# Moving the first row transfers, the counting row and the first gate loads in a two-layer expert-retrieval kernel

## The edit

The eight first row transfers move from the start of the gate-matrix block to the start of the expert block. The counting row gets a place of its own and is loaded at the end of retrieval, once the last query weights have been split. Before the last gate store is issued, SyncE issues the first two gate loads: five of the six token blocks from DRAM, the sixth straight from `gmat` in SBUF, and also the first v block, which has a buffer of its own. The remaining three v blocks, and all later loads, wait for the last store as before. The memset of `y` moves from the start of the expert block to the point after the dot products. The load of the next layer's first weights waits for the last `hidden`.

```diff
+    gmat, = place(88608, ("gmat", [P, 2, NKEYS, GB], F32))
+    stage, hot1, hot2 = place(154656, ...
+    iota, = place(178720, ("iota", [P, NKEYS], F32))
+    v_first, = place(24576, ("v_first", [P, D], F32))
...
                 for j in range(3, 2 * RH):
                     load_wq(j)
+                sp.wait_ge(wq_split, 2 * RH - 1)
+                sp.dma_start(iota[:, :], a["iota"]).then_inc(e_load, 16)
...
-                sp.dma_start(iota[:, :], a["iota"]).then_inc(e_load, 16)
                 for j in range(4):
                     sp.dma_start(u_raw[:, j, :, :], a["u"][l, j]).then_inc(u_in[j], 16)
...
+                def store(i, b):
+                    sp.wait_ge(gm_taken, i * (2 * quads) + (b + 1) * quads + 8)
+                    if b == 1 and isinstance(i, int):
+                        sp.wait_ge(gm_stored[0], 16 * turns + 16)
+                        sp.wait_ge(staged, turns + 1)
+                        for q in range(2):
+                            blocks = slice(4 * q, 4 * q + 4)
+                            sp.dma_start(gt[:, q, 0:NB - 1, :, :].rearrange("p b k t -> p b (k t)"),
+                                         gates_dram[0:NB - 1, :, 4 * q * GB:4 * (q + 1) * GB].rearrange("b p n -> p b n")
+                                         ).then_inc(g_in[q], 16)
+                            sp.dma_start(gt[:, q, NB - 1, :, :], gmat[:, 0, blocks, :]).then_inc(g_own, 16)
+                        sp.dma_start(v_first[:, :], a["v"][l, 0]).then_inc(v_in[0], 16)
+                    sp.dma_start(gates_dram[i * 2 + b], gmat[:, 1 - b, :, :].rearrange("p a b -> p (a b)")).then_inc(gm_stored[b], 16)
...
             @block.gpsimd
             def _(pool):
-                for n in range(RING):
-                    gather(pool, n)
                 for s in mixer_sems:
                     pool.sem_clear(s)
...
                 sp.wait_ge(gm_stored[1], 16 * (NB // 2) + 16)
-                load_g(0, 0)
-                for b in range(4):
+                for b in range(1, 4):
                     load_v(0, b)
-                load_g(0, 1)
...
+                sp.wait_ge(hid_psum, NKEYS + 2)
                 sp.dma_start(w_raw[0], a["w_first"][l]).then_inc(w_first, 16)
...
             @block.gpsimd
             def _(pool):
+                for n in range(RING):
+                    gather(pool, n)
                 for j in range(NKEYS):
...
                 low_u(0, 0)
                 low_u(0, 1)
-                link(dve.memset(y[:, :, :], 0.0))
+                dve.wait_ge(g_own, 32)
...
+                dve.wait_ge(gm_stored[1], 16 * (NB // 2) + 16)
+                link(dve.memset(y[:, :, :], 0.0))
                 dve.wait_ge(dots_act, 1)
```

More of the change, by code:

```diff
@@ L309, in build_program @@
     picked_rows, u_raw = place(39456, ("picked_rows", [P, RING, D], F32), ("u_raw", [P, 4, KD, P], F32))
[L310 to L316, removed]
+    gmat, = place(88608, ("gmat", [P, 2, NKEYS, GB], F32))
+    stage, hot1, hot2 = place(154656, ("stage", [P, 3, 2 * GB], F32), ("hot1", [P, HOTS, 4, NKEYS], F32),
+                              ("hot2", [P, HOTS, 4, NKEYS], F32))
+    iota, = place(178720, ("iota", [P, NKEYS], F32))
+    v_first, = place(24576, ("v_first", [P, D], F32))
+    y, v_rest = place(88608, ("y", [P, GT, D], F32), ("v_rest", [P, 3, D], F32))
+    gt, v_hi, v_lo, a_hi, a_lo, dots, dots_now, u_hi = place(
+        121376, ("gt", [P, 2, NB, 4, GB], F32), ("v_hi", [P, 2, D], F32R), ("v_lo", [P, 2, D], F32R),
+        ("a_hi", [P, 4, TD], F32R), ("a_lo", [P, 4, TD], F32R), ("dots", [P, GT, SLOTS], F32),
+        ("dots_now", [P, GT, BODY * PER // GT], F32), ("u_hi", [P, 2, KD, P], F32R))
+    u_lo, = place(171712, ("u_lo", [P, 2, KD, P], F32R))
     bwd = xn[:, :, :].rearrange("p a b -> p (a b)")[:, 0:NT * 256].rearrange("p (t e) -> p t e", t=NT)
@@ L1663, in build_program @@
     gm_stored = [K.sem(f"gm_stored{i}") for i in range(2)]
+    g_own = K.sem("g_own")
     def gather(pool, n):
@@ L1677, in _ @@
             def _(sp):
-                sp.dma_start(iota[:, :], a["iota"]).then_inc(e_load, 16)
                 for j in range(4):
                     sp.dma_start(u_raw[:, j, :, :], a["u"][l, j]).then_inc(u_in[j], 16)
[L1681 to L1685, removed]
+                def store(i, b):
[11 more added lines that the diff above has]
+                    sp.dma_start(gates_dram[i * 2 + b], gmat[:, 1 - b, :, :].rearrange("p a b -> p (a b)")).then_inc(gm_stored[b], 16)
+                with sp.Fori(0, turns - 1) as i:
+                    store(i, 0)
+                    store(i, 1)
+                store(turns - 1, 0)
+                store(turns - 1, 1)
             @block.vector
@@ L1796, in build_program, with v_raw @@
     DOTS = GT * SLOTS
+    def v_raw(b):
+        return v_first[:, :] if b % 4 == 0 else v_rest[:, b % 4 - 1, :]
     def experts(l):
@@ L1809, in load_v @@
                         sp.wait_ge(v_split, g * BODY + b - 3)
-                    sp.dma_start(v_raw[:, b % 4, :], a["v"][l, g * BODY + b]).then_inc(v_in[b % 4], 16)
+                    sp.dma_start(v_raw(b), a["v"][l, g * BODY + b]).then_inc(v_in[b % 4], 16)
                 def load_g(g, q):
-                    if q >= 2:
-                        sp.wait_ge(gated, g * BODY + 4 * q - 4)
+                    sp.wait_ge(gated, g * BODY + 4 * q - 4)
                     sp.dma_start(gt[:, q % 2, :, :, :].rearrange("p b k t -> p b (k t)"),
@@ L1891, in high_v @@
                     act.wait_ge(out_psum, g * BODY + b + 3)
-                    act.activation(v_hi[:, b % 2, :], v_raw[:, b % 4, :], ACT.Copy).then_inc(v_high, 1)
+                    act.activation(v_hi[:, b % 2, :], v_raw(b), ACT.Copy).then_inc(v_high, 1)
                 def body(g, last=False):
@@ L1951, in low_v @@
                     dve.wait_ge(v_high, g * BODY + b + 1)
-                    dve.tensor_tensor(v_lo[:, b % 2, :], v_raw[:, b % 4, :], v_hi[:, b % 2, :], ALU.subtract).then_inc(v_split, 1)
+                    dve.tensor_tensor(v_lo[:, b % 2, :], v_raw(b), v_hi[:, b % 2, :], ALU.subtract).then_inc(v_split, 1)
                 def dot(g, m):
```

## What the kernel has to compute

```python
def one(xt):                                   # 128 tokens
    q = (xt @ w_q).reshape(PEER_TOKBLOCK, PEER_HEADS, 2, half)
    s1 = jnp.einsum('thd,kd->thk', q[:, :, 0], subkeys[0])
    s2 = jnp.einsum('thd,kd->thk', q[:, :, 1], subkeys[1])
    v1, i1 = lax.top_k(s1, PEER_TOPK)
    v2, i2 = lax.top_k(s2, PEER_TOPK)
    ...
    sc, pos = lax.top_k(cand, PEER_TOPK)       # 16 of 256 per head, 8 heads
    eidx = jnp.take_along_axis(cidx, pos, axis=-1)
    g = jax.nn.softmax(sc.astype(jnp.float32), axis=-1).astype(xt.dtype)
    act = jax.nn.gelu(jnp.einsum('thkd,td->thk', jnp.take(u_tab, eidx, axis=0), xt))
    return jnp.einsum('thk,thkd->td', g * act, jnp.take(v_tab, eidx, axis=0))
```

## Baseline

| what | before |
|---|---|
| median of 3 runs | 3896.06 us (3894.3 to 3900.74) |
| profiled execution | 3908.66 us, its span 3906.7 us |
| TensorE busy | 3561.3 us, 91% of the span |
| VectorE busy | 3424.8 us, 88% |
| GpSimd busy | 2007.9 us, 51% |
| row transfers (software queue) | 536.94 MB in all, 34.7% of the DMA engines' span |
| granted TensorE clock, mean | 0.95 |

### One profiled run, no edit

The page is one execution under the profiler, slowest core; times in us unless marked ns, Lnnn a source line. Parts: engine busy times, 40 slices in busy tenths (PEclk is TensorE's granted clock), DMA queues, the critical chain, the costliest instruction groups (busy, mean ns, idle before and its releaser), DMA issues. The chain is left out here.

```text
span 3906.7 us, 60698 instructions
## 1 busy us (share of the span) xinstructions
PE 3561.3 (91%) x20300; PEld 3205.7 (82%) x20300; DVE 3424.8 (88%) x7139; ACT 1416.1 (36%) x2490; POOL 2007.9 (51%) x1556
## 2 busy tenths in 40 slices
PE   4979999489999999999977999967899999999997
PEld 4957799478999999999977678966799999999996
DVE  8965759898999999999989567798899999999998
ACT  3332332383333333333333222326633333333332
POOL 0000123586777777777600002227777777777774
PEclk9978999799999999999988789988999999999998
DMA  6610101249999999999856001103699999999996
GB/s 242 234 67 24 57 28 39 109 209 387 405 405 405 401 393 404 399 401 400 334 184 223 23 1 62 39 23 157 261 404 405 405 405 401 394 401 402 398 402 251
DMA packets 307499, 1033.73 MB, mean 265 GB/s; under 512 B 31225, under 2 KB 83257, under 8 KB 301185
## 3 DMA queue, kind: packets, MB, share of 16 engines
q0 software_dynamic: 147456, 536.94, 34.7%
q1 hardware_dynamic: 159874, 494.71, 33.4%
HBM read 977.97 MB, written 53.56 MB: 264 GB/s over the span
## 5 line engine op out<-in xcount | busy, mean ns | idle before, releaser
L1668 POOL DMA_INDIRECT picked_rows<-in_u_rows,chosen x512 | 788.7, 1540 | 338.8 <-DVE dots_now L1958 184.7
L1668 POOL DMA_INDIRECT picked_rows<-in_v_rows,chosen x512 | 813.2, 1588 | 257.0 <-DVE y L1966 137.3
L1850 PE MATMUL ps<-hd_hi,u_hi 128*128 128x384 f32 x2048 | 699.2, 341 | 21.4 <-DVE a_lo L1948 12.7
L1850 PE MATMUL ps<-hd_hi,u_lo 128*128 128x384 f32 x2048 | 696.9, 340 | 0.0
L1850 PE MATMUL ps<-hd_lo,u_hi 128*128 128x384 f32 x2048 | 695.9, 340 | 0.0
L1966 DVE SCALAR_TENSOR_TENSOR y<-picked_rows,dots_now,y 128x1024 f32<-128x1024 f32 x512 | 644.2, 1279 | 1.3 <-DMA picked_rows<-in_v_rows,chosen 1.2
L1958 DVE CUSTOM_DVE_ANT_0 picked_rows<-picked_rows,h2rows 128x1024 f32<-128x1024 f32 x512 | 615.0, 1221 | 0.0
L1861 PE MATMUL ps<-v_hi,a_hi 128*128 128x512 f32 x1536 | 479.3, 393 | 0.0
L1861 PE MATMUL ps<-v_hi,a_lo 128*128 128x512 f32 x1536 | 475.5, 391 | 0.0
L1861 PE MATMUL ps<-v_lo,a_hi 128*128 128x512 f32 x1536 | 473.6, 390 | 0.0
L1892 ACT ACTIVATE v_hi<-v_raw 128x1024 fp32r<-128x1024 f32 x256 | 271.7, 1061 | 508.1 <-PE ps L1861 507.7
(11 more groups left out here) (315 smaller groups left out, 6933.7 us busy)
## 6 DMA issues: line engine op xcount, KB each, us to landing
u_raw<-in_u SPq DMA_DIRECT2D x256, 512.0 KB, 12.0
v_raw<-in_v SPq DMA_DIRECT2D x256, 512.0 KB, 6.7
mod_ring<-in_ada SPq DMA_DIRECT2D x96, 512.0 KB, 4.3
gates_dram<-gmat SPq DMA_DIRECT2D x12, 4096.0 KB, 11.6
gt<-gates_dram SPq DMA_DIRECT2D x64, 768.0 KB, 13.3
wq<-in_wq SPq DMA_DIRECT2D x32, 512.0 KB, 3.5
w_odd<-in_w_in SPq DMA_DIRECT2D x8, 1024.0 KB, 5.5
w_even<-in_w_in SPq DMA_DIRECT2D x8, 1024.0 KB, 6.9
```

The lines of the kernel that those rows point to most:

```text
L1668: pool.indirect_dma_start(picked_rows[:, n % RING, :], None, a[table], bass.IndirectOffsetOnAxis(ap=chosen[:, m % GT, m // GT:m // GT + 1] ...
L1850: ins = pe.matmul(ps[:, b % 2, 0:TD], (u_hi, u_lo)[wl][:, b % 2, k, :], (hd_hi, hd_lo)[hl][:, k, :], start=(k == 0 and n == 0), stop=(k == ...
```

## On the chip

New time over old: 0.997, so close to no change.

The changed kernel takes 3885.49 us (median of 12 runs, 3873.2 to 3900.44) against 3900.51 us of the kernel before (12 runs, 3890.39 to 3914.8). The medians are 15.0 us apart. The ratio of the runs is 0.997, with a 95% interval of 0.9957 to 0.9983; it is not the quotient of the two medians, and it makes the gain 11.7 us, with 6.6 to 16.8 us inside the interval. The profiled spans are 3906.7 and 3891.2 us.

What follows compares the result with a forecast made beforehand. VectorE was taken to pace the gate matrices, with shared DMA traffic delaying TensorE at the experts. Per layer 8 - 3 - 1 = 4 us to 8 us, 8 to 16 in all, 12 taken: 3884 us, range 3868 to 3898.

Steps and rivals of the forecast that it cites:

- The earlier start: Gate matrices: without the row transfers and the counting-row load there, the last gate store comes about 8 us earlier per layer.
- The start of the experts: Expert block: TensorE loses the gained 6 us again at keys two to five, about 3 us more, and memset at most 1.76.
- The row transfers cost as traffic: Start of the experts: eight moved transfers, 4.2 MB, share busy DMA engines; 10 us of traffic at 408 GB/s.
- early gate loads: Start of the experts: loading gates ahead of the last store removes most of TensorE's 6.36 us idle, worth up to 6 us.
- The strongest way to the other side: Experts: saturated DMA engines, moved bytes cost 10 us, late v and u loads 3 more per layer; 3906 us; slower 0.09.
- The memset beside the dot products: Expert block: moving the memset of `y` beside the dot products costs at most 1.76 us.

## Looking back

### Why the prediction came out right, and which steps missed

The prediction was 3884 us with a range of 3868 to 3898; the measured median is 3885.49 us, 0.3% below the kernel before. The cause of the gain is in two parts. The last gate store of the two layers is due 18.7 us sooner in all, and 7.7 us of that go at the start of the experts, where five loads are issued ahead of the store and the moved row transfers share the DMA engines with it: 11.0 us net. And the expert tiles' new SBUF places let TensorE run each key in 8.327 instead of 8.36 us, 8.3 us over both layers. With the new places kept and the row transfers, the counting row and the first loads put back, the kernel had a ratio of 0.9982 (interval 0.9968 to 0.9996).

- *The earlier start, about 8 us per layer: right for the moment the last store is due.* From the chosen rows to that moment took 141.4 and 138.5 us before (142.3 and 140.8 us in a second profile) and 130.6 us after. The store itself is issued 3.1 us later than it is due, behind the five loads, so it comes only 7.7 and 4.8 us sooner. Counted from the chosen rows, VectorE began 0.2 us and GpSimd 1.5 us later than the prediction had them. With the transfers alone put back at the old place the length was 139.4 and 138.7 us; so the eight transfers are nearly all of the gain, and the counting row little.
- *The start of the experts, a net loss of 3 us plus up to 1 us for the memset: right in size, wrong in place.* It measured 3.9 and 3.8 us. The prediction had TensorE's idle of 6.36 us shrink and come back at the second to fifth key. In fact it stayed, at 6.55 us, before the third hidden key: the gates no longer waited, but VectorE's next instruction needed the first row, used 16.5 us after its issue, and the products that TensorE needs stand behind it. The five loads issued ahead of the last store also held up the block's end: the first hidden matmul came 6.6 us after the first of them, where it had come 3.6 us after the last store. In both layers these 3.0 us are most of the net loss; the prediction had no such term. The later keys then ran without a gap.
- *The row transfers cost as traffic, and early gate loads win up to 6 us of it back: right in size.* Moved without the early loads, the transfers lengthened the time from the due store to the last block of output matmuls by 9.1 and 9.4 us, where the prediction had 6 and 3 us; the early loads then took 4.9 and 5.9 us off. The two do not add: with the transfers at the old place the same early loads won only 1.2 and 0.4 us. With the dot products put behind all that feeds TensorE, the same time was lost at the second v block and the fifth u block (8.7 us), and the stage stayed as long as the changed kernel's to 0.4 us. With the moved transfers in flight and the gate loads behind the store, the first gate load was used 13.2 us after its issue, and 5.5 us after it with the transfers at the old place. The Trainium skill, "DMA: Bandwidth & Descriptors", section "SWDGE vs HWDGE vs iDMA", says that transfers issued by GpSimd and by SyncE sit in different queues of each DMA engine and that the engine takes turns between them. The trace agrees in so far as the gate load went from 5.5 to 13.2 us beside row transfers; how the engine divides its time, no run here shows.
- *The strongest way to the other side, the full 10 us and 3 us more per layer: it did not come.* With the early gate loads in place, moving the row transfers cost 5.5 and 3.9 us at the start of the experts, and the distance from key to key was 8.32 to 8.33 us from the first key on. Why no more of the traffic showed stays open.
- *The memset beside the dot products, up to 1.76 us: no cost seen.* In the first layer it runs at 1411.56 us for 1.76 us and no key is longer than 8.33 us.
- *Missed altogether: the pace.* The prediction took the time per key as fixed. It had no term for where the tiles lie, and the new places gave 4.1 us per layer. That the total still fell near the forecast is partly luck: the reordering alone is worth 11.0 us, near the 12 us of the forecast, the stage as a whole 19.3 us, and 3.8 us of that are lost outside it in the profiled executions (1.4 us before the first gate matrices, 0.9 us between the layers, 1.5 us at the end). Why they are lost there is not shown.

The ratios of the variants scatter by more than these parts, and one plain fact is needed to read them: the attention stage between the loads of the output weights and of the first gate took 117 to 130 us in the profiled executions, with no edit to it. In the profiled pair itself it took 125.1 to 125.2 us in both layers of both kernels, so it does not explain their difference; the medians of the variants may hold a part of it. So the shares above are taken from the stage itself and not from the medians. Whether an edit elsewhere changes how often attention is short stays open.

### What to carry to other kernels

Moving transfers out of a stage with spare DMA time (a share of 0.38 to 0.50 in the 20 us windows from 755 to 855 us of the kernel before) into one with a share of 1.03 gives part of the gain back: here the move won 16.8 us at the gate matrices and cost 9.4 us at the experts, and without the early gate loads it won 15.7 us and cost 18.5 us. Look for the first consumer of each moved transfer, and for what stands behind it in that engine's order. When tiles move to other addresses along with a reordering, run the new places alone first; here they were worth 8.3 of 19.3 us, and a shift of the old kernel by 896 bytes took 28.3 us off the same 125 keys of the two layers. To see the pace of an engine that is never idle, count instructions per window or measure from start to start: busy time reads 380.00 of 380 us in all these kernels.

### What the runs showed of the hardware that was not expected

TensorE's pace at a granted clock of 1.00 changed with where its tiles lie in SBUF. The same 42 matmuls per key took 8.36 us in both profiled executions of the kernel before, 8.327 us in all five kernels with the new places wherever no wait intervened, and 8.247 us with the old places shifted by 896 bytes. From the old places to the new ones the output matmuls change (4.118 to 4.088 us per key); with the shift the hidden ones change too (4.242 to 4.165 us). Either kind was faster where its own tiles (v and a for the outputs, u for the hidden ones) start 544 bytes past a multiple of 2048, counted from the origin of the kernel's placement, and slower at 1696 or 1728 bytes. The Trainium skill, "SBUF — State Buffer", section "SBUF: two separate sides", says that TensorE never waits on another engine for its SBUF ports. These runs show a pace that places alone change by 1.4%, and not whether a port, PSUM or the matmul itself is where it is lost; the tiles were not shifted one at a time, and no third offset was tried.

The length of the attention stage goes with the granted clock. In the kernel with the new places and the old order of transfers it was 0.96 in a window of 117 us in the first layer:

```profile
301.00:418.00 117.00, 111.84 (x737) 89.17 (x745) 80.67 (x224) 28.85 (x80) 0.00 (x0) 0.96 0.05 19
```

In the changed kernel with its row transfers alone put back it was 0.86 in a window of 131 us, for the same instructions:

```profile
303.00:434.00 131.00, 125.78 (x746) 99.04 (x752) 81.61 (x226) 28.86 (x80) 0.00 (x0) 0.86 0.05 17
...
363.00:393.00 30.00, 29.32 (x129) 22.93 (x131) 12.46 (x35) 4.93 (x14) 0.00 (x0) 0.61 0.00 1
```

In the second the mean clock was 0.61 from 363 to 393 us, a mix of the two levels of 1.2 and 2.4 GHz, with TensorE busy before, in and after that stretch. Why it fell is not shown. From load to load the stage differs by 13 us between the two executions, about the gain measured for the whole change.
